# Another order of work in the first stage of a two-block network kernel, with the first norm's statistics moved into it

## What was changed

The small vectors go onto ScalarE's DMA queue, those of the sine layers first. SyncE's queue loads the filters' constants first, then x, positions, chunk 0, ctx and chunks 1 to 3. TensorE and VectorE do the sine layers, then the turning of x, the whole first order of the filters, the turning of ctx, and the modulation chunks after that, with the second order between them. The L1 norm is multiplied into the spectra as VectorE takes them out of PSUM, instead of into the taps; ScalarE no longer copies spectra. The squares of `H`, their sum, the root and its reciprocal are made in the first stage into `rstd0`, and the first feed-forward gets them ready made (`prepared`); its splits of weight tiles stand in another order on ScalarE.

```diff
 # modulation, sync
             sp.dma_start(ident[:], t["c_ident"]).then_inc(ident_in, 16)
+            filters.load(sp)
             sp.dma_start(xin[:, 0:TT, :], ...).then_inc(x_in, 16)
             sp.dma_start(pos[:], ...).then_inc(x_in, 16)
+            ring.load(sp, 0, chunks[0])
             sp.dma_start(xin[:, TT:2 * TT, :], ...).then_inc(ctx_in, 16)
-            filters.load_window(sp)
-            ring.load(sp, 1, chunks[1])
-            filters.load_bases(sp)
-            ring.load(sp, 2, chunks[2])
-            ring.load(sp, 3, chunks[3])
+            sp.dma_start(fold[:], t["c_fold"]).then_inc(fold_in, 16)
+            for n in range(1, ring.slots):
+                ring.load(sp, n, chunks[n])
             refill(sp, ring, chunks, C_MOD, MOD_FIRST)
             sp.wait_ge(filters.stored, 32)
 # modulation, vector
+            filters.arithmetic(dve, 0)
...
+            filters.arithmetic(dve, 1)
+            dve.wait_ge(x_in, 32)
+            for a in range(TT):
+                dve.tensor_tensor(xin[:, a, :], xin[:, a, :], pos[:, a, :], ALU.add).then_inc(x_ready, 1)
+            for i in range(2, 8):
+                filters.arithmetic(dve, i)
...
+            take_rows(0)
+            take_rows(1)
+            filters.arithmetic(dve, 8)
+            dve.wait_ge(summed, 1)
+            dve.tensor_scalar(rstd, ps[:, 7, :], 1.0 / D, RMS_EPS, ALU.mult, ALU.add).then_inc(mean_ready, 1)
+            filters.arithmetic(dve, 9)
+            take_rows(2)
+            take_rows(3)
+            for i in range(10, 14):
+                filters.arithmetic(dve, i)
+            take_rows(4)
+            dve.wait_ge(root_ready, 1)
+            dve.reciprocal(rstd, rstd)
+            for n in range(5, MOD_FIRST):
+                take_rows(n)
 # modulation, scalar (behind the DMA issues of the small vectors)
             filters.layer(act, 0)
+            filters.layer(act, 1)
...
             turned_tiles(0)
-            filters.layer(act, 1)
+            filters.magnitudes(act, 0)
             turned_tiles(4)
-            filters.activations(act)
+            act.wait_ge(turned_out, 8)
+            for d in range(DT):
+                act.activation(squares[:, d, :], H[:, d, :], ACT.Square).then_inc(squared, 1)
+            filters.store(act, 0)
+            filters.magnitudes(act, 1)
+            act.wait_ge(mean_ready, 1)
+            act.activation(rstd, rstd, ACT.Sqrt).then_inc(root_ready, 1)
+            filters.store(act, 1)
 # modulation, tensor (behind the sine layers); chunk(n) is the loop's old body
+            turn_tiles(0)
+            pe.wait_ge(turned_out, 4)
+            for i in range(2, 8):
+                filters.products(pe, i)
+            turn_tiles(4)
...
+            chunk(0)
+            chunk(1)
+            filters.products(pe, 8)
+            pe.wait_ge(filters.scaled, 1)
+            for d in range(DT):
+                pe.wait_ge(squared, d + 1)
+                ins = pe.matmul(ps[:, 7, :], S["ones"][:], squares[:, d, :], start=(d == 0), stop=(d == DT - 1))
+            ins.then_inc(summed, 1)
+            pe.wait_ge(mean_ready, 1)
+            filters.products(pe, 9)
+            chunk(2)
+            chunk(3)
+            for i in range(10, 14):
+                filters.products(pe, i)
+            for n in range(4, MOD_FIRST):
+                chunk(n)
             fold_rows(MOD_FIRST - 1)
 # HyenaFilters.products, Fourier products
-            pe.wait_ge(self.scaled, o + 1)
+            pe.wait_ge(self.taps_ready, 4 * o + 4)
 # HyenaFilters.arithmetic
-            self.dve_step(dve.reciprocal(rn[:], rn[:]))
-            dve.wait_ge(self.taps_ready, 4 * o + 4)
-            dve.tensor_tensor(hk, hk, rn[:].unsqueeze(1).to_broadcast([P, 4, BW]), ALU.mult).then_inc(self.scaled, 1)
+            dve.reciprocal(rn[:], rn[:]).then_inc(self.scaled, 1)
+            dve.wait_ge(self.scaled, o + 1)
+        else:
+            m = k - 2
+            dve.wait_ge(self.spectrum, 4 * o + m + 1)
+            dve.tensor_tensor(self.KS[:, o, m, :], ps[:, 1 + m, :], rn[:], ALU.mult).then_inc(self.spectrum_out, 1)
 # Norm, with a ready rstd: no sum, no statistics, and on ScalarE
     def act_before(self, act, tiles):
+        if self.prepared:
+            tiles.upper(act, 0)
+            self.modulate(act, 0)
+            return
     def act_tile(self, act, tiles, q):
+        if self.prepared:
+            if q < DT:
+                self.high(act, q)
+            if q + 1 < len(tiles):
+                tiles.upper(act, q + 1)
+            if q + 1 < DT:
+                self.modulate(act, q + 1)
+            return
 # first_block
+    S["rstd0"] = S["masks"][:].rearrange("p r l c -> p (r l c)")[:, 0:2 * T]
-        feed_forward(nc, S, ring, chunks, 2 * T, 0, 2, C_FFN0, "f0")
+        feed_forward(nc, S, ring, chunks, 2 * T, 0, 2, C_FFN0, "f0", S["rstd0"])
```

More of the change, by code:

```diff
@@ L188, with turn_bank @@
 MOD_CHUNKS, MOD_FIRST = 18, 10
-FILTER_STEPS_BEHIND = [[0], [1], [2], [3], [4, 5], [6, 7], [8], [9], [10, 11], [12, 13]]
+def turn_bank(i):
+    return 1 + i if i < 4 else 5 + i % 2
 WIN_ORDER = [0, 1, 2, 5, 6, 7, 8, 9, 10, 11, 3, 4]
@@ L226, in modulation @@
     ps, ident = S["ps"], S["ident"]
-    H, modv, VA, VB, VC = S["H"], S["modv"], S["VA"], S["VB"], S["VC"]
+    H, modv, VA, VB, VC, rstd = S["H"], S["modv"], S["VA"], S["VB"], S["VC"], S["rstd0"]
     with ExitStack() as ctx:
@@ L233, in modulation @@
         pos = ctx.enter_context(nc.sbuf_tensor("pos", [P, TT, D], F32))
+        squares = xin[:].rearrange("p a (b n) -> p (a b) n", b=2)
         silc = ctx.enter_context(nc.sbuf_tensor("silc", [P, DT, 32], F32))
@@ L237, in modulation @@
         fold = S["fold"]
[L238 to L241, removed]
+        (ident_in, fold_in, vec_in, layer_vec_in, x_in, ctx_in, x_ready, vec_turned, vec_out, layer_vec_turned,
+         layer_vec_out, silc_zero, c_ready, turned, turned_out, rows_out, folded, squared, summed, mean_ready, root_ready,
+         dve_step, *filter_sems) = semaphores(
+            ctx, nc, """ident_in fold_in vec_in layer_vec_in x_in ctx_in x_ready vec_turned vec_out layer_vec_turned
+            layer_vec_out silc_zero c_ready turned turned_out mod_rows_out mod_folded mod_squared mod_summed
+            mod_mean_ready mod_root_ready mod_dve_step """ + " ".join(f"hf_{s}" for s in HyenaFilters.SEMAPHORES.split()))
         block = ctx.enter_context(nc.Block())
@@ L277, in _, with take_rows @@
             dve.memset(silc[:], 0.0).then_inc(silc_zero, 1)
+            dve.wait_ge(layer_vec_turned, 1)
+            dve.tensor_copy(VC[:], ps[0:64, 7, 256:260]).then_inc(layer_vec_out, 1)
+            dve.wait_ge(layer_vec_out, 1)
+            filters.arithmetic(dve, 0)
             dve.wait_ge(vec_turned, 1)
[L279 to L282, removed]
+            dve.tensor_copy(VA[:], ps[:, 0, 0:VA_ROWS]).then_inc(vec_out, 1)
+            dve.tensor_copy(VB[:], ps[:, 0, 128:128 + VB_ROWS]).then_inc(vec_out, 1)
+            filters.arithmetic(dve, 1)
[4 more added lines that the diff above has]
+                filters.arithmetic(dve, i)
+            def take_rows(n):
                 dve.wait_ge(ring.used, n + 1)
@@ L307, in _ @@
         def _(act):
[L308 to L311, removed]
+            row = lambda a, n: a.rearrange("(r c) -> r c", c=n)
+            for i, name in enumerate(("hyena_b1", "hyena_freq1", "hyena_b2", "hyena_freq2")):
+                act.dma_start(rowsC[i:i + 1, :], t[name]).then_inc(layer_vec_in, 16)
+            for at, src in ((VA_MODB, row(t["mod_b"][0], P)), (VA_C, row(t["c"][0], P)),
+                            (VA_CCTX, row(t["c_ctx"], P)), (VA_FNORM, row(t["final_norm_w"], P)),
+                            (VA_CONVB, row(t["hyena_conv_b"][0], P)),
+                            (VA_HYB, t["hyena_bias"][0].rearrange("o (r c) -> (o r) c", c=P)),
+                            (VA_HNORM, t["hgrn_norm_w"])):
+                act.dma_start(rowsA[at:at + src.shape[0], :], src).then_inc(vec_in, 16)
+            for at, src in ((VB_CONVW, t["hyena_conv_w"][0].rearrange("j (r c) -> (j r) c", c=P)),
+                            (VB_LB, t["hgrn_lb_logits"].rearrange("l d (r c) -> (l d r) c", c=P))):
+                act.dma_start(rowsB[at:at + src.shape[0], :], src).then_inc(vec_in, 16)
             def turned_tiles(first):
@@ L317, in turned_tiles @@
                     act.activation(H[:, d:d + 4, a * P:(a + 1) * P],
-                                   ps[:, 1 + i % 4, :].rearrange("p (d t) -> p d t", d=4), ACT.Copy).then_inc(turned_out, 1)
+                                   ps[:, turn_bank(i), :].rearrange("p (d t) -> p d t", d=4), ACT.Copy).then_inc(turned_out, 1)
             filters.layer(act, 0)
+            filters.layer(act, 1)
+            act.wait_ge(vec_out, 1)
+            act.wait_ge(silc_zero, 1)
+            act.activation(silc[:, :, 0:2], VA[:, VA_C:VA_C + 2 * DT].rearrange("p (s k) -> p k s", s=2),
+                           ACT.Silu).then_inc(c_ready, 1)
@@ L326, in _ @@
```

(79 more changed lines are left out.)

## The program it belongs to

```python
h = x + grid_pos_embed(n_lat)[None]                       # 256 tokens x 1024; hc = ctx has the same shape
m  = split(silu(c) @ mod_w + mod_b, 9)                    # modulation: shift, scale, gate, three times
mc = split(silu(c_ctx) @ mod_w + mod_b, 9)
h  = h + 0.5 * m[2] * swiglu(rms_norm(h) * (1 + m[1]) + m[0], wg, wu, wd)     # first feed-forward; hc likewise
# hyena_kernels: two sine layers, taps, window, L1 norm over time; then used as spectra
h = sin(fr1 * (z @ w1 + b1)); h = sin(fr2 * (h @ w2 + b2)); h = (h @ w3) * window
kern = concat(h[:, :, 0], flip(h[:, :, 1]))
kern = kern / (sum(abs(kern), axis=0) + eps);  kf = rfft(kern)
```

## The kernel as it stood

| | before |
|---|---|
| median of three runs | 2806.51 us (2801.96 to 2808.82) |
| profiled execution | 2801.64 us, span 2799.9 us |
| TensorE (PE) busy over the span | 2408.3 us, 86% |
| VectorE (DVE) busy | 1072.1 us, 38% |
| ScalarE (ACT) busy | 613.3 us, 22% |
| DMA read from memory | 594.03 MB, mean 214 GB/s |

### Profiler output for the unedited kernel

One profiled execution on the slowest core, in us unless ns is written; L12 is line 12 of the kernel. 1 busy time (PEld: TensorE's weight loads), 2 busy tenths in 40 slices (PEclk: granted clock), 3 DMA queues, 4 the chain that ended last, 5 costly groups with the idle time before them and its releaser, 6 DMA issues. The chain is left out here.

```text
span 2799.9 us, 30844 instructions
## 1 busy us (share of the span) xinstructions
PE 2408.3 (86%) x12945; PEld 1646.3 (59%) x12945; DVE 1072.1 (38%) x2297; ACT 613.3 (22%) x1040; POOL 2.2 (0%) x8
## 2 busy tenths in 40 slices
PE   5889999799785989959786998999699678999896
PEld 2378888589672789938673433433288643433342
DVE  2142345457663255624854211111137633211112
ACT  1242234445320055601211111100112111011110
POOL 0000000000000000000000000000000000000000
PEclk9999999999897999979898999999899898999998
DMA  9512232235332245253006899999730048999995
GB/s 327 201 60 91 84 120 83 80 122 187 139 121 75 90 151 173 84 170 113 9 8 269 340 431 431 430 431 430 255 129 1 16 177 338 430 431 430 430 430 245
DMA packets 131287, 599.27 MB, mean 214 GB/s; under 512 B 11708, under 2 KB 24326, under 8 KB 105734
## 3 DMA queue, kind: packets, MB, share of 16 engines
q1 hardware_dynamic: 129990, 591.96, 53.4%
q10 hardware_dynamic: 1152, 5.24, 0.5%
HBM read 594.03 MB, written 3.15 MB: 213 GB/s over the span
## 5 line engine op out<-in xcount | busy, mean ns | idle before, releaser
L138 DVE TENSOR_TENSOR n_w_low<-weights,n_w_high 128x512 fp32r<-128x512 f32 (+1 forms) x376 | 250.3, 668 | 340.3 <-ACT n_w_high L132 340.1
L151 PE MATMUL ps<-n_NH,n_w_high 128*128 128x256 f32 (+1 forms) x1056 | 345.1, 327 | 16.3 <-DVE n_w_low L138 16.1
L151 PE MATMUL ps<-n_NL,n_w_high 128*128 128x256 f32 (+1 forms) x1056 | 344.1, 326 | 0.0
L151 PE MATMUL ps<-n_NH,n_w_low 128*128 128x256 f32 (+1 forms) x1056 | 343.9, 326 | 0.0
L132 ACT ACTIVATE n_w_high<-weights 128x512 fp32r<-128x512 f32 (+1 forms) x376 | 229.3, 614 | 387.8 <-PE ps L151 386.4
L2632 PE MATMUL ps<-more,XT 128*64 128x512 f32 x1120 | 295.9, 594 | 10.6 <-DMA weights<-in_moe_w_up 6.5
L2632 PE MATMUL ps<-weights,XT 128*64 128x512 f32 x928 | 257.1, 602 | 7.9 <-DMA weights<-in_moe_w_up 7.9
L151 PEld LDWEIGHTS ps<-n_NH,n_w_high 128*128 128x128 f32 x1056 | 201.9, 191 | 34.8 <-DVE n_NL L432 16.6
L151 PEld LDWEIGHTS ps<-n_NH,n_w_low 128*128 128x128 f32 x1056 | 201.9, 191 | 16.5
L151 PEld LDWEIGHTS ps<-n_NL,n_w_high 128*128 128x128 f32 x1056 | 202.0, 191 | 16.3
L2632 PEld LDWEIGHTS ps<-more,XT 128*64 128x64 f32 x1120 | 93.1, 137 | 170.7 <-issue 170.2
(11 more groups left out here) (543 smaller groups left out, 3352.5 us busy)
## 6 DMA issues: line engine op xcount, KB each, us to landing
more<-in_moe_w_up SPq DMA_DIRECT2D x38, 2048.0 KB, 31.7
more<-in_moe_w_down SPq DMA_DIRECT2D x38, 2048.0 KB, 28.4
weights<-in_moe_w_gate SPq DMA_DIRECT2D x32, 2048.0 KB, 29.2
more<-in_moe_w_gate SPq DMA_DIRECT2D x32, 2048.0 KB, 30.9
weights<-in_moe_w_up SPq DMA_DIRECT2D x26, 2048.0 KB, 29.5
weights<-in_moe_w_down SPq DMA_DIRECT2D x26, 2048.0 KB, 29.0
weights<-in_w_in SPq DMA_DIRECT2D x20, 2048.0 KB, 8.1
weights<-in_mod_w SPq DMA_DIRECT2D x18, 2048.0 KB, 9.1
```

Source lines behind the costliest of these rows:

```text
L138: dve.tensor_tensor(low, self.source(q), high.bitcast(F32), ALU.subtract).then_inc(self.low_ready, 1)
L151: ins = pe.matmul(out, a, b, start=(first and i == 0), stop=(last and i == 2))
```

## Expected

TensorE was taken to bound the feed-forward behind its first product, carrying the first stretch's gain to the end. About 18 us from the norm's part and 8 from TensorE's order gave about 27 us: 2779 us, range 2768 to 2791.

## Timing with the edit

Faster: a run takes 0.98% less time than it did.

The changed kernel takes 2778.6 us (median of four runs, 2776.85 to 2782.98) against 2807.66 us for the kernel before on the same chip: ratio 0.9902, 95% interval 0.9882 to 0.9921, or 22 to 33 us less. 2779 was forecast. The profiled execution after took 2779.22 us.

The account below looks back on a forecast made before the run.

Parts of the forecast that it names:

- Behind the barrier only one scaling, one modulation and the split of the first tile are left: Start of the first feed-forward: this remaining work takes about 4 us, so the first product comes some 6 us after the last fold.
- The spectra store is issued before the last chunks: End of the first stage: the last spectra store goes out before the last chunks, so its landing no longer delays the block's close.
- The norm's part: Between the first stage's arithmetic and the first feed-forward product: reciprocal made in the stage and store landing hidden, about 18 us.
- the order brings 8: TensorE's order in the first stage: small filter loads ahead and spectra scaled; last fold near 115 instead of 123.3 us.
- Both kinds of gap: TensorE in the first stage: the second modulation chunk's wait up to 34.53 us and two waits for normalized taps close.
- The last fold: End of the first stage on TensorE: start at 16.5 us, plus 89.5 busy, moved sum 7 and new waits, ends near 115.
- 1 to 3 us of waits: TensorE in the first stage: allowance of 1 to 3 us for new waits, within the sum for the last fold.
- the 1 to 3 us given: Modulation chunks 8 and 9 can load only after chunks 4 and 5 are used, which may cost 1 to 3 us.
- The way to end slower: Four-slot ring, held until chunk 0 is used at about 47 us, starves last loads by over 27 us: about 2816 us; slower 0.01.
- The forecast time, 2779 us: Whole kernel: 2779 us, range 2768 to 2791, with the gain of about 27 us carried to the end; faster 0.95.

## Afterwards

### Why the prediction was right, and where its sum was off

The main cause: the new order of the first stage, and the first norm's statistics made inside it, let the first product of the first feed-forward start 24.7 us earlier, at 123.65 instead of 148.39 us. TensorE, busy 248.0 of the next 248 us in either kernel, carries that shift on: it is 25.1 us when the first expert weights are issued, about 1470 us into the kernel. The profiled spans differ by 22.5 us and the medians by 29.1 (interval 22 to 33).

Shown by halves: with the new order alone, the norm's statistics left in the feed-forward, the first product starts at 131.37 us (17.0 earlier than before, in an execution whose TensorE came up to speed as late as in the profiles of the whole change). With the statistics alone moved, in the old order, it starts at 138.86 us (9.5 earlier). Together they give 24.7, where the sum would be 26.5. In the times the norm's share is less clear: on one chip the whole change was 6.4 us faster than the order alone (2778.47 against 2784.84 us), with intervals that overlap, and on another chip the order alone came out at 0.9904 of the kernel before, as the whole change does.

Point by point:

- **Behind the barrier only one scaling, one modulation and the split of the first tile are left, so the first product comes some 6 us after the stage's last work on TensorE (the last fold).** Right: 5.87 us, where it was 25.1 before.
- **The spectra store is issued before the last chunks, and its landing is hidden.** Right. VectorE waits 1.12 us at the barrier; with the store issued after the last fold it waits 8.00 us and the first product comes at 127.57 us.
- **The norm's part brings about 18 us and is the surer one; the order brings 8.** The sum was about right, but these are not what each half brings. The moved sum of squares takes 7.13 us of TensorE inside the stage and was charged to the order's side; and the hidden store, counted with the norm, comes with the new order. Measured alone, the norm is worth 9.5 us and the order 17.0.
- **Both kinds of gap that were named close: the wait for the second modulation chunk, and the two waits for normalized taps.** Right: the first two chunks now run back to back in 3.64 us, where the second had waited 4.03 us for its weights, and the Fourier products wait for no norm. But TensorE was idle for 17.5 us between 17 and 124 us, and these gaps are 11.5 of it. One of 5.22 us, before the turning of x, was left out; its counterpart now lies ahead of TensorE's start at 19.17. Scaling the spectra was worth more than the two gaps of 3.75 us that it removed. In the new order the first filter order has no chunk behind which VectorE's reciprocal could hide: with the taps scaled again TensorE waits 6.59 and 2.41 us and the first product comes 10.5 us later.
- **The last fold, the small products behind the last modulation chunk, ends near 115 us.** Missed by 2.8 us: 117.8. The sum was a start at 16.5, 96.5 us of work and 1 to 3 us of waits. The start was 19.17: VectorE's addition of the positions waited for them until 17.89, and its first half took another 1.3 us. The work was less, 92.32 us busy between 17 and 118, in part because two products of the sine layers, 2.2 us in all, now run ahead of it; the waits came to 6.3 (117.8 - 19.17 - 92.32). That it missed by only 2.8 us is in part luck, as the smaller work made up for the later start and the longer waits. The term that failed most is the waits. The largest is 3.38 us for the last modulation chunk, whose slot comes free only after the second order's Fourier products. Behind it the chunk and the folds ran at half rate. With two chunks put ahead of those products both were gone, and the first product came at 117.41 us, 6.2 us earlier: the ring cost that much, about half of it as wait and half as slower work, not the 1 to 3 us given.
- **The way to end slower, in which the ring starves the last chunks and the first weights by over 27 us.** It did not happen; 6.2 us is what the ring took.
- **The forecast time, 2779 us.** The measured median is 2778.6. A hit this close is luck: by the trace the first product gained 24.7 us where about 27 were forecast, and one kernel's runs differ by more than that.
- **The small loads on ScalarE's queue** were not priced by themselves. With them back on SyncE the turning of x starts at 23.54 instead of 19.17 us, and the first product 4.25 us later.

What stays open: the same kernel's runs spread over some 15 us (before: 2797.88 to 2813.37 us in one series of 13), so effects of 4 us are shown by the traces alone. The 4 us between the 24.7 of the trace and the 29.1 of the medians are inside the interval and stay unexplained; the profiled execution of the kernel before was one of its faster ones (2801.64 us against a median of 2807.66). Nor is a shift always carried whole: with the statistics alone moved, the 9.5 us at the first product were 6.4 us at the load of the routing weights some 1230 us into the kernel, and the cause of that is open.

### What to carry to other kernels

When a step is moved out of a serial stretch, charge it where it lands: the norm's chain of 20 us left the gap between the stages, but its sum took 7 us of a stage that TensorE also bounds, so the move by itself gained half of what the gap suggested. A per-column scale can be applied after the product that uses it, which takes a slow reciprocal (3.35 us here) off the critical engine's path. In a ring of slots, look at which use frees the slot of the last load: here two uses put ahead of work that needs no slots brought 6.2 us. A store that a barrier waits for belongs far ahead of it: issued after the last fold, it cost 3.9 us here.

### What was not expected of the hardware

TensorE came up to full rate at different points in executions of the same kernel, the one with the new order and the norm's statistics left in the feed-forward. Behind the turning of x, which follows an idle time of 5.6 to 5.9 us, the eight matmuls of the taps took 7.19 us in one execution and 3.70 us in another, and the magnitudes 6.00 and 3.89 us. The first product moved from 131.37 to 125.11 us, nearly all of it by this: 6.3 us, nearly what moving the statistics gains on top of the new order (7.7) and as much as the late last chunk costs (6.2). The two executions are from two chips, but on the second chip the whole change took 7.19 us for its taps too, and the DMA traffic was the same, 388 GB/s between 23.3 and 27 us in both; what decides stays open. The two durations stand near 2 to 1, like the levels of 1.2 and 2.4 GHz, but the granted clock of the slow stretch reads 1.00 in the profile; the busy time by stretch of the whole change:

```profile
23.50:30.60 7.10, 7.07 (x8) 2.49 (x8) 2.08 (x3) 1.26 (x2) 0.00 (x0) 1.00 1.05 387
...
110.60:114.20 3.60, 3.56 (x16) 0.59 (x16) 0.00 (x0) 0.00 (x0) 0.00 (x0) 0.50 1.05 386
```

At 110.60, where TensorE had waited 3.38 us for a chunk, the column shows 0.50 and the chunk takes 3.64 us; at 23.50 the matmuls are as slow and the column shows 1.00, so near the start of this profile the durations say more than the column. The Trainium skill's page "TensorE: Matmul & The Clock Gate" (section "What's actually happening") says that the number of slow matmuls at a start differs from run to run of one kernel, and its section "Seeing it yourself" that recorded clock events are not always reliable; both agree with these rows.
